# A decoder layer on eight cores: the q and g chunks consumed in between the x projection's tiles

## The chip, the cores and the metric

One Trainium2 chip, all eight of its NeuronCores. Each core runs the same program and computes 64 of the 512 rows of the output. The metric is the device time of one execution in microseconds (us), taken on the slowest core. There is no traffic between the cores: what all 512 rows need (the recurrence over time, the keys and values) each core computes for itself.

The engines are named as in the profile: PE (TensorE, matmuls), PEld (its weight loads), DVE (VectorE), ACT (ScalarE), POOL (GpSimd), SP (SyncE, which here only issues transfers).

## The reference, cut to what matters

```python
def hybrid_mixer(hn, w_in, conv_w, conv_b, w_rgate, b_rgate, w_igate, b_igate, lru_lambda, ...):
    proj = hn @ w_in                       # 512 x 2048 by 2048 x 5120
    q, k, v, x_lru, g_lru = split(proj)    # 1024 columns each
    y_attn = stick_breaking_attention(heads(q), heads(k), heads(v))
    xc = causal_depthwise_conv(x_lru, conv_w, conv_b)
    h = rg_lru(xc, ...)                    # per block of 128 channels, see below
    y_lru = h * gelu(g_lru)
    return concatenate([rmsnorm(y_attn), rmsnorm(y_lru)]) @ w_out

def rg_lru(x, ...):                        # h_t = a_t h_{t-1} + sqrt(1 - a_t^2) (i_t x_t)
    r = sigmoid(block_diag_linear(x, w_rgate, b_rgate))
    i = sigmoid(block_diag_linear(x, w_igate, b_igate))
    log_a = LRU_C * r * log_sigmoid(lru_lambda)
    a, mult = exp(log_a), sqrt(-expm1(2 * log_a))
    return associative_scan(combine, (a, mult * (i * x)))

x = x + rmsnorm(hybrid_mixer(rmsnorm(x), ...))
x = x + rmsnorm((silu(hn @ w_gate) * (hn @ w_up)) @ w_down)    # hn = rmsnorm(x), 11 groups of 512
```

All data is float32. Where all 512 rows enter a product (x_lru, the scores, the attention's weights) the kernel writes each factor as a high and a low fp32r part and makes three products of them; the products of a core's own 64 rows are made in plain fp32.

## The kernel before, in words

**Weights as a stream.** All weights and activations arrive in chunks of 1 MB (128 partitions x 2048 floats). A list `plan` (L69 to L100) gives their order, and SP issues one transfer for each in exactly this order (L328 to L335). They go into 21 slots: a ring of 9, 8 of `late`, 2 of `spare` and 2 of `wide`; the last 12 can be used only once the data that lives there has been used (`first_free`, L280 to L290: `spare` from the last x tile on, `late` and `wide` during the scores and the attention's weighted sums). A small planner (L291 to L304) gives each chunk the slot that is free first by the `due` times that `use` writes down; these times choose slots only, and at run time SP waits on a semaphore of the slot's former holder (`before`, L329 to L331). After the eighth chunk of the feed-forward's first group, `("gu", 7)`, SP waits for `u_made` 16 (L338), the end of the attention's weighted sums, loads the residual rows and the gain rows, and goes on with the stream.

**The first stage, around the change.** PE projects x_lru in eight tiles of 128 channels (one for each head of the recurrence), 48 matmuls each (`x_tile`, `later_tile`, L358 to L376). For each tile n, ACT and DVE first split its weight chunk (`wx_part` L644, `wx_rest` L843); ACT's part waits for `x_done` n - 1, the end of tile n - 2, whose buffer it takes over. When a tile is done:

- DVE: `conv(n)` (L857), five instructions, sets `x_out` and `xc_ready`;
- PE: `gates(n)` (L394), two fp32 products into banks 4 and 5; it waits for `xc_ready` n + 1 and for `ri_ready` 2n, the reading of the two banks by ACT;
- ACT: `gate_values(n)` (two Sigmoid), `decay(n, .)` (a Tanh and two Exp), `mult_root(n)` (Sqrt), with three loads of a function table per head;
- DVE: `recur(n)` (L875): `recur_in` after `decay`, `recur_on` after the Sqrt, with the scan; it ends in `lru_done`.

In the kernel before PE runs tile n and then gates(n - 3) at once; all of q and g (`own_rows` L404, 8 chunks of 4 matmuls each for q and for g, both accumulated in bank 6) come after the last x tile, with gates(5), (6) and (7) between them. Then come `queries_wide(0)` and `(1)` (L424; eight units of two products of q with w_k, each unit in a bank of its own; unit 4 waits for `ri_ready` 16), the turning of g after its Gelu on ACT, and `turn_wide(0)` (L443), which needs all eight units copied out by ACT (`wide_part`) and DVE (`wide_rest`).

**What follows** is 16 steps of scores, the softmax-like stretch on ACT and DVE (`suffix`, `log_weights`), 16 steps of the weighted sum, the output projection, and the feed-forward of 11 groups, each with 8 `gu` and 4 `down` chunks (L624 to L634).

Nothing reorders the work of an engine: each engine runs its instructions in the order in which they are written out, and an instruction that waits holds up all behind it.

Of the kernel before, what the change touches and what calls it, by code (L numbers as in the profile page):

```python
# [15 lines left out]
ALU = mybir.AluOpType  # L16
# [3 lines left out]
P = 128  # L20
CORES = 8
HEADS = 8
# [21 lines left out]
def decoder_layer(nc, xT, x_rows, x_own, valid, col_gains, row_gains, lru_params, gate_w, w_x, w_q, w_k, w_g,  # L44
# [26 lines left out]
    def use(kind, numbers, start, each):  # L71
        for m, n in enumerate(numbers):
            plan.append((kind, n))
            due[kind, n] = start + each * (m + 1)
# [4 lines left out]
    use("xT", [1, 2, 3], 25, 2)  # L79
    use("wx", range(2, 8), 24, 12)  # L80
    use("q", range(8), 113, 2.4)
    use("g", range(8), 136, 1.9)
    use("k", range(4), 155, 2)
    Z_START, U_START = 163, 236
    use("k", range(4, 6), Z_START + 7, 2)
# [19 lines left out]
    with ctx:  # L105
# [179 lines left out]
        for n in range(2):  # L285
            first_free[RING + 8 + n] = (x_done, HEADS)
            free_at.append(104)
        for n in range(2):
# [24 lines left out]
        def until_used(engine, *key):  # L313

            engine.wait_ge(*freed[key])
# [34 lines left out]
        def _(pe):  # L350
# [27 lines left out]
            def input_sums():  # L378

                pe.wait_ge(sum_sq_made, KT)  # L380
                pe.wait_ge(own_sq_made, 1)
                for b in range(TB):
                    pe.matmul(bank[6][:, b:b + 1], sum_sq[:, b * P:(b + 1) * P], ones[:, 0:1],
                              start=(b == 0), stop=False, skip_group_check=True)
                pe.matmul(bank[6][:, TB:TB + 1], own_sq[:, :, :].rearrange("p a n -> p (a n)"), ones[:, 0:1],
                          start=False, stop=True, skip_group_check=True).then_inc(in_sums, 1)
# [147 lines left out]
            later_tile(2)  # L534
            input_sums()
            later_tile(3, row_scales)
            gates(0)
            for n in range(4, 8):
                later_tile(n)
                gates(n - 3)  # L540
            pe.wait_ge(own_made, 1)
            pe.wait_ge(in_mean, 1)
            own_rows("q", bank[6], range(4))
            gates(5)
            own_rows("q", bank[6], range(4, 8))
            gates(6)
            pe.wait_ge(q_scaled, 1)
            turn(bank[7], q_sb, HH, q_turned)
            own_rows("g", bank[6], range(4))
            gates(7)  # L550
            own_rows("g", bank[6], range(4, 8))

            pe.wait_ge(x_out, HEADS - 1)
            pe.wait_ge(qT_ready, 1)
            queries_wide(0)
            pe.wait_ge(x_out, HEADS)
            pe.wait_ge(g_scaled, 1)
            queries_wide(1)
# [79 lines left out]
        def _(act):  # L638
# [69 lines left out]
            act.wait_ge(coef_ready, 2)  # L708
            for n in range(HEADS):
                if n + 4 < HEADS:  # L710
                    wx_part(n + 4)
                if n < HEADS - 2:
                    gate_values(n)
                    for which in range(3):
                        decay(n, which)
                    mult_root(n)

# [8 lines left out]

            gate_values(HEADS - 2)
            act.wait_ge(q_turned, 1)
            nc.scalar.activation(qT, bank[7].rearrange("p (a n) -> p a n", a=HH), ACT.Copy).then_inc(qT_ready, 1)
            for which in range(3):  # L730
                decay(HEADS - 2, which)
            mult_root(HEADS - 2)
            gate_values(HEADS - 1)
            for which in range(3):
                decay(HEADS - 1, which)
            mult_root(HEADS - 1)
            wide_part(0)
            act.wait_ge(g_scaled, 1)
            nc.scalar.activation(g_sb[:, :], g_sb[:, :], ACT.Gelu_apprx_tanh).then_inc(gelu_ready, 1)
# [96 lines left out]
        def _(dve):  # L836
# [82 lines left out]
            for n in range(2):  # L919
# [9 lines left out]
            dve.wait_ge(in_sums, 1)  # L929
            nc.vector.tensor_scalar(mean_in, bank[6][:, 0:TB + 1], 1.0 / D, EPS, ALU.mult, ALU.add)\  # L930
                .then_inc(in_mean, 1)
# [14 lines left out]

            for n in range(HEADS):
                if n + 4 < HEADS:
                    wx_rest(n + 4)
                if n == HEADS - 2:  # L950
                    until_used(dve, "q", 7)
                    nc.vector.tensor_scalar(q_sb[:, :], bank[6], rstd_own, SCALE, ALU.mult, ALU.mult)\
                        .then_inc(q_scaled, 1)
                if n + 1 < HEADS:
                    conv(n + 1)
                if n < HEADS - 2:
                    recur(n)

# [7 lines left out]

            recur(HEADS - 2)
            recur(HEADS - 1)
            wide_rest(0)
            until_used(dve, "g", 7)  # L970
            nc.vector.tensor_scalar(g_sb[:, :], bank[6], rstd_own, None, ALU.mult).then_inc(g_scaled, 1)
            wide_rest(1)
            dve.wait_ge(g_turned, 1)
            yl = yT[:, HEADS:2 * HEADS, :]
            step(nc.vector.tensor_tensor(y_raw.rearrange("p (h c) n -> p h c n", h=2),
# [242 lines left out]
```

## Time and profile before

| | |
|---|---|
| median of the runs | 687.81 us (lowest 686.82) |
| the profiled execution, its own time | 688.79 us |
| its span, first to last instruction, slowest core (core 2) | 687.0 us |
| spans of all eight cores | 678.5 to 687.0 us |
| mean granted TensorE clock | 0.936 to 0.946 |
| PE / DVE / ACT busy | 559.3 / 163.3 / 165.3 us |
| read from HBM | 208.20 MB, 304 GB/s over the span |

Times in the rows are us from the start of the span of core 2. The profiled execution took 1.8 us more than its span. An engine's busy time tells little by itself here, as the kernel has stages with different limits; the stretches and the timelines below are read one by one. A wait is given in brackets behind the instruction that ended it, with the releaser that the profile infers.

### The profile page before, as it was taken

To read this page: it belongs to the slowest core of one execution; us is meant where nothing else is said; L and a number is where in the kernel's file an instruction comes from. 1 tells how busy PE (TensorE), PEld (TensorE's weight loads), DVE (VectorE), ACT (ScalarE), POOL (GpSimd) and SP (SyncE) were. 2 spreads that over 40 slices of the span, in tenths; PEclk is the share of its full clock that TensorE was granted. 3 is DMA by queue.
4 is the path that set the end of the run, shared out by engine and by line. 5 is a ranking of instruction groups with operands and counts; after the bars stand their busy time and mean duration, and the time that the engine had idled before them with its cause. 6 is when DMAs were issued, how large, how long until landed. Compare 5 with 4: busy or idle time off the path is not lost.

```text
span 687.0 us, 6087 instructions; the slowest of 8 cores (678.5 to 687.0 us)
## 1 busy us (share of the span) xinstructions
PE 559.3 (81%) x2602; PEld 269.7 (39%) x2602; DVE 163.3 (24%) x240; ACT 165.3 (24%) x207; POOL 4.6 (1%) x21
## 2 busy tenths in 40 slices
PE   1999999998999799969999987777666656665764
PEld 0777776335694688633333322121111111111111
DVE  2876676754322611030000000000000000000001
ACT  3762876873226532310000000000000000000001
POOL 2000000000000000000000000000000000000000
PEclk9999999999999899987888888888999999999999
DMA  8996213999999999799999999999999999999991
GB/s 252 332 327 209 108 62 131 312 350 344 344 321 321 310 346 321 219 342 343 336 348 341 334 342 343 341 340 337 335 342 332 348 341 344 338 340 345 339 347 70
DMA packets 30313, 209.11 MB, mean 304 GB/s; under 512 B 4560, under 2 KB 4560, under 8 KB 4944
## 3 DMA queue, kind: packets, MB, share of 16 engines
q1 hardware_dynamic: 28816, 207.63, 89.4%
q10 hardware_dynamic: 1472, 1.11, 0.6%
q8 instruction: 20, 0.33, 0.3%
q14 instruction: 5, 0.04, 0.0%
HBM read 208.20 MB, written 0.52 MB: 304 GB/s over the span
## 4 chain that ended last, share of the span: by engine, by line
PE 47%; DMA 43%; ACT 4%; DVE 4%; issue 1%; SPq 1%; DVEq 0%; ACTq 0%
DMA late<-w_in_ffn 16%; PE z_ps L606 11%; DMA late<-w_down 10%; DMA ring<-w_in_ffn 10%; PE bank L518 5%; DMA wide<-w_in_ffn 5%; PE z_ps L354 4%; PE z_ps L356 4%; PE z_ps L355 4%; DMA ring<-xT 3%; PE bank L354 3%; PE bank L414 3%; PE bank L356 3%; PE bank L355 3%; PE bank L507 2%; PE bank L401 2%
## 5 line engine op out<-in xcount | busy, mean ns | idle before, releaser
L606 PE MATMUL z_ps<-ring,own 128*64 128x512 f32 x288 | 76.5, 665 | 22.5 <-DMA ring<-w_in_ffn 22.5
L606 PE MATMUL z_ps<-late,own 128*64 128x512 f32 x272 | 71.3, 660 | 23.1 <-DMA late<-w_in_ffn 23.1
L354 PE MATMUL z_ps<-act_hi,wx_hi 128*128 128x512 f32 x96 | 39.4, 411 | 17.2 <-DVE act_lo L851 15.4
L606 PEld LDWEIGHTS z_ps<-ring,own 128*64 128x64 f32 x288 | 20.2, 148 | 75.1 <-issue 37.7
L518 PE MATMUL bank<-late,h_sb 128*64 128x512 f32 x144 | 37.6, 645 | 14.4 <-DMA late<-w_down 13.5
L606 PEld LDWEIGHTS z_ps<-late,own 128*64 128x64 f32 x272 | 19.3, 147 | 73.3 <-issue 38.9
L821 ACT ACTIVATE silu_sb<-z_ps 128x256 f32<-128x256 f32 x6 | 2.3, 384 | 188.0 <-PE z_ps L421 188.0
L518 PE MATMUL bank<-ring,h_sb 128*64 128x512 f32 x144 | 37.4, 647 | 11.4 <-DMA ring<-w_down 11.4
L821 ACT ACTIVATE silu_sb<-bank 128x256 f32<-128x256 f32 x5 | 1.9, 384 | 167.2 <-PE bank L421 167.2
L356 PE MATMUL z_ps<-act_hi,wx_lo 128*128 128x512 f32 x96 | 38.0, 395 | 0.0
L355 PE MATMUL z_ps<-act_lo,wx_hi 128*128 128x512 f32 x96 | 37.9, 395 | 0.0
L1099 DVE TENSOR_SCALAR gu_sb<-z_ps,stat 128x512 f32<-128x512 f32 x11 | 8.3, 751 | 121.2 <-PE z_ps L606 121.2
L1102 DVE TENSOR_TENSOR h_sb<-z_ps,silu_sb 128x256 f32<-128x256 f32 x6 | 2.6, 425 | 112.5 <-ACT silu_sb L821 112.5
L1102 DVE TENSOR_TENSOR h_sb<-bank,silu_sb 128x256 f32<-128x256 f32 x5 | 2.1, 425 | 114.3 <-ACT silu_sb L821 114.3
L606 PE MATMUL z_ps<-wide,own 128*64 128x512 f32 x80 | 23.0, 703 | 6.8 <-DMA wide<-w_in_ffn 6.6
L354 PEld LDWEIGHTS z_ps<-act_hi,wx_hi 128*128 128x128 f32 x96 | 18.4, 192 | 22.7 <-issue 15.9
L354 PE MATMUL bank<-soft_hi,act_hi 128*128 128x512 f32 (+1 forms) x64 | 23.7, 370 | 3.3 <-DVE soft_lo L1030 3.3
L518 PEld LDWEIGHTS bank<-late,h_sb 128*64 128x64 f32 x144 | 9.7, 143 | 41.5 <-issue 20.4
L414 PE MATMUL bank<-ring,own 128*64 128x512 f32 x112 | 25.1, 596 | 0.0
L518 PEld LDWEIGHTS bank<-ring,h_sb 128*64 128x64 f32 x144 | 10.1, 145 | 37.9 <-issue 20.6
L354 PE MATMUL z_ps<-wq_hi,act_hi 128*128 128x512 f32 (+1 forms) x64 | 22.0, 343 | 1.0 <-DVE wq_lo L841 1.0
L356 PE MATMUL bank<-soft_hi,act_lo 128*128 128x512 f32 (+1 forms) x64 | 21.8, 341 | 0.0
(210 smaller groups left out, 777.2 us busy)
## 6 DMA issues: line engine op xcount, KB each, us to landing
ring<-w_in_ffn SPq DMA_DIRECT2D x36, 1024.0 KB, 33.6
late<-w_in_ffn SPq DMA_DIRECT2D x34, 1024.0 KB, 32.7
ring<-w_down SPq DMA_DIRECT2D x18, 1024.0 KB, 33.4
late<-w_down SPq DMA_DIRECT2D x18, 1024.0 KB, 33.1
ring<-w_out_rows SPq DMA_DIRECT2D x12, 1024.0 KB, 18.4
wide<-w_in_ffn SPq DMA_DIRECT2D x10, 1024.0 KB, 32.8
ring<-w_x SPq DMA_DIRECT2D x8, 1024.0 KB, 24.9
ring<-w_q SPq DMA_DIRECT2D x8, 1024.0 KB, 12.5
```

Source lines behind the costliest of these rows:

```text
L354: pe.matmul(ps, lh, rh, start=start, stop=False, skip_group_check=shared)
L355: pe.matmul(ps, lh, rl, start=False, stop=False, skip_group_check=shared)
L356: return pe.matmul(ps, ll, rh, start=False, stop=stop, skip_group_check=shared)
L401: mm = pe.matmul(bank[4 + g], gates_sb[:, n, g, :], xc[:, n % 2, :], start=True, stop=True)
L414: mm = pe.matmul(ps[hp * OWN:(hp + 1) * OWN, :], own[:, kt, :], w[:, at:at + NC], start=kt == 0, stop=kt == KT - 1)
L507: mm = pe.matmul(bank[7][hp * OWN:(hp + 1) * OWN, hh * P:(hh + 1) * P], uT[:, kt % 3, row:row + OWN], chunk("v", n)[:, at:at + P], start=k ...
L518: mm = pe.matmul(banks[c // 2][hp * OWN:(hp + 1) * OWN, :], lhs, chunk(kind, n)[:, c * NC:(c + 1) * NC], start=first, stop=last)
L606: mm = pe.matmul(ps[hp * OWN:(hp + 1) * OWN, :], own[:, kt, :], chunk("gu", 8 * i + n)[:, at:at + NC], start=kt == 0, stop=kt == KT - 1)
L821: nc.scalar.activation(silu_sb[:, :, :], gate, ACT.Silu).then_inc(silu_ready, 1)
L1099: nc.vector.tensor_scalar(gu_sb[:, :], bank[i % 2], rstd_ffn, None, ALU.mult).then_inc(gu_out, 1)
L1102: nc.vector.tensor_tensor(h_sb[:, i % 2, :, :], up, silu_sb[:, :, :], ALU.mult).then_inc(h_ready, 1)
```

## The change

The order of the consumption is written anew, on four engines at once.

- PE: `own_rows` of q and g run between the x tiles, in pieces of 1 to 4 chunks, q into bank 6 and g into bank 7; gates(0) to gates(6) follow sooner after their tile and have pieces of `own_rows` between them; gates(7) stands between `queries_wide(0)` and `queries_wide(1)`. The turning of q goes into bank 6 and stands ahead of tile 6. The sums of the input's squares go to bank 5.
- SP: the plan orders the chunks of q and g in between those of w_x, and the due times of the slots are new; `spare` is counted as free at 144 in place of 104.
- ACT and DVE: the heads are written out one after the other to match; on ACT `wide_part(0)` now stands ahead of head 7 and the Gelu behind it; on DVE `conv(7)` comes after `recur(6)`, and `recur(7)` between `wide_rest(0)` and `wide_rest(1)`.

The instructions themselves, their number and their shapes stay the same.

```diff
--- before.py
+++ after.py
@@ -77,11 +77,20 @@
     use("xT", [0], 24, 1)
     use("wx", [1], 12, 1)
     use("xT", [1, 2, 3], 25, 2)
-    use("wx", range(2, 8), 24, 12)
-    use("q", range(8), 113, 2.4)
-    use("g", range(8), 136, 1.9)
-    use("k", range(4), 155, 2)
-    Z_START, U_START = 163, 236
+    use("wx", [2], 35, 1)
+    use("wx", [3], 47, 1)
+    use("q", range(3), 51, 1.8)
+    use("wx", [4], 66, 1)
+    use("q", range(3, 6), 71, 1.8)
+    use("wx", [5], 82, 1)
+    use("q", [6, 7], 90, 1.8)
+    use("wx", [6], 94, 1)
+    use("g", [0], 94, 1.8)
+    use("wx", [7], 110, 1)
+    use("g", range(1, 4), 111, 1.8)
+    use("g", range(4, 8), 129, 1.8)
+    use("k", range(4), 148, 2)
+    Z_START, U_START = 157, 229
     use("k", range(4, 6), Z_START + 7, 2)
     use("k", range(6, 8), Z_START + 18, 2)
     use("xn", [0], U_START - 16, 4)
@@ -284,7 +293,7 @@
             free_at.append(Z_START + 10.5 * (u + 1) if u >= 2 else U_START + 34 + 12 * u)
         for n in range(2):
             first_free[RING + 8 + n] = (x_done, HEADS)
-            free_at.append(104)
+            free_at.append(144)
         for n in range(2):
             first_free[RING + 10 + n] = (wide_turned, 4 * (n + 3))
             free_at.append(Z_START + 27 + 11 * n)
@@ -380,9 +389,9 @@
                 pe.wait_ge(sum_sq_made, KT)
                 pe.wait_ge(own_sq_made, 1)
                 for b in range(TB):
-                    pe.matmul(bank[6][:, b:b + 1], sum_sq[:, b * P:(b + 1) * P], ones[:, 0:1],
+                    pe.matmul(bank[5][:, b:b + 1], sum_sq[:, b * P:(b + 1) * P], ones[:, 0:1],
                               start=(b == 0), stop=False, skip_group_check=True)
-                pe.matmul(bank[6][:, TB:TB + 1], own_sq[:, :, :].rearrange("p a n -> p (a n)"), ones[:, 0:1],
+                pe.matmul(bank[5][:, TB:TB + 1], own_sq[:, :, :].rearrange("p a n -> p (a n)"), ones[:, 0:1],
                           start=False, stop=True, skip_group_check=True).then_inc(in_sums, 1)
 
             def row_scales():
@@ -533,28 +542,34 @@
                 x_tile(n, range(4 * q, 4 * q + 4))
             later_tile(2)
             input_sums()
+            pe.wait_ge(own_made, 1)
+            own_rows("q", bank[6], range(3))
             later_tile(3, row_scales)
             gates(0)
-            for n in range(4, 8):
-                later_tile(n)
-                gates(n - 3)
-            pe.wait_ge(own_made, 1)
-            pe.wait_ge(in_mean, 1)
-            own_rows("q", bank[6], range(4))
+            own_rows("q", bank[6], range(3, 6))
+            gates(1)
+            later_tile(4)
+            gates(2)
+            own_rows("q", bank[6], [6, 7])
+            own_rows("g", bank[7], [0])
+            gates(3)
+            later_tile(5)
+            gates(4)
+            own_rows("g", bank[7], range(1, 4))
+            pe.wait_ge(q_scaled, 1)
+            turn(bank[6], q_sb, HH, q_turned)
+            later_tile(6)
             gates(5)
-            own_rows("q", bank[6], range(4, 8))
+            own_rows("g", bank[7], range(4, 8))
             gates(6)
-            pe.wait_ge(q_scaled, 1)
-            turn(bank[7], q_sb, HH, q_turned)
-            own_rows("g", bank[6], range(4))
-            gates(7)
-            own_rows("g", bank[6], range(4, 8))
+            later_tile(7)
 
             pe.wait_ge(x_out, HEADS - 1)
             pe.wait_ge(qT_ready, 1)
+            pe.wait_ge(g_scaled, 1)
             queries_wide(0)
+            gates(7)
             pe.wait_ge(x_out, HEADS)
-            pe.wait_ge(g_scaled, 1)
             queries_wide(1)
             pe.wait_ge(gelu_ready, 1)
             pe.wait_ge(wide_out_d, 2)
@@ -706,14 +721,26 @@
             act.wait_ge(in_mean, 1)
             nc.scalar.activation(root_in, mean_in, ACT.Sqrt).then_inc(in_root, 1)
             act.wait_ge(coef_ready, 2)
-            for n in range(HEADS):
-                if n + 4 < HEADS:
-                    wx_part(n + 4)
-                if n < HEADS - 2:
-                    gate_values(n)
-                    for which in range(3):
-                        decay(n, which)
-                    mult_root(n)
+
+            def head_values(n):
+                gate_values(n)
+                for which in range(3):
+                    decay(n, which)
+                mult_root(n)
+
+            wx_part(4)
+            head_values(0)
+            wx_part(5)
+            head_values(1)
+            wx_part(6)
+            head_values(2)
+            head_values(3)
+            wx_part(7)
+            head_values(4)
+            act.wait_ge(q_turned, 1)
+            nc.scalar.activation(qT, bank[6].rearrange("p (a n) -> p a n", a=HH), ACT.Copy).then_inc(qT_ready, 1)
+            head_values(5)
+            head_values(6)
 
             def wide_part(dc):
                 if dc >= 2:
@@ -724,17 +751,8 @@
                     copy_high(wide[:, dc % 2, hh, :], unit_bank(unit), wide_out_a)
 
 
-            gate_values(HEADS - 2)
-            act.wait_ge(q_turned, 1)
-            nc.scalar.activation(qT, bank[7].rearrange("p (a n) -> p a n", a=HH), ACT.Copy).then_inc(qT_ready, 1)
-            for which in range(3):
-                decay(HEADS - 2, which)
-            mult_root(HEADS - 2)
-            gate_values(HEADS - 1)
-            for which in range(3):
-                decay(HEADS - 1, which)
-            mult_root(HEADS - 1)
             wide_part(0)
+            head_values(7)
             act.wait_ge(g_scaled, 1)
             nc.scalar.activation(g_sb[:, :], g_sb[:, :], ACT.Gelu_apprx_tanh).then_inc(gelu_ready, 1)
             wide_part(1)
@@ -927,7 +945,7 @@
             step(nc.vector.tensor_scalar(neg2, pos, -2.0, None, ALU.mult))
             nc.vector.tensor_scalar(neg, pos, -1.0, None, ALU.mult).then_inc(coef_ready, 1)
             dve.wait_ge(in_sums, 1)
-            nc.vector.tensor_scalar(mean_in, bank[6][:, 0:TB + 1], 1.0 / D, EPS, ALU.mult, ALU.add)\
+            nc.vector.tensor_scalar(mean_in, bank[5][:, 0:TB + 1], 1.0 / D, EPS, ALU.mult, ALU.add)\
                 .then_inc(in_mean, 1)
             dve.wait_ge(in_root, 1)
             step(nc.vector.reciprocal(rstd_in, root_in))
@@ -944,17 +962,29 @@
             dve.wait_ge(coef_ready, 2)
             conv(0)
 
-            for n in range(HEADS):
-                if n + 4 < HEADS:
-                    wx_rest(n + 4)
-                if n == HEADS - 2:
-                    until_used(dve, "q", 7)
-                    nc.vector.tensor_scalar(q_sb[:, :], bank[6], rstd_own, SCALE, ALU.mult, ALU.mult)\
-                        .then_inc(q_scaled, 1)
+            def head(n):
                 if n + 1 < HEADS:
                     conv(n + 1)
-                if n < HEADS - 2:
-                    recur(n)
+                recur(n)
+
+            wx_rest(4)
+            head(0)
+            wx_rest(5)
+            head(1)
+            wx_rest(6)
+            head(2)
+            until_used(dve, "q", 7)
+            nc.vector.tensor_scalar(q_sb[:, :], bank[6], rstd_own, SCALE, ALU.mult, ALU.mult)\
+                .then_inc(q_scaled, 1)
+            head(3)
+            wx_rest(7)
+            head(4)
+            head(5)
+            until_used(dve, "g", 7)
+            dve.wait_ge(q_turned, 1)
+            nc.vector.tensor_scalar(g_sb[:, :], bank[7], rstd_own, None, ALU.mult).then_inc(g_scaled, 1)
+            recur(6)
+            conv(7)
 
             def wide_rest(dc):
                 if dc >= 2:
@@ -964,13 +994,11 @@
                     dve.wait_ge(wide_made, unit + 1)
                     nc.vector.tensor_copy(wide[:, dc % 2, hh, :], unit_bank(unit)).then_inc(wide_out_d, 1)
 
-            recur(HEADS - 2)
+            wide_rest(0)
             recur(HEADS - 1)
-            wide_rest(0)
-            until_used(dve, "g", 7)
-            nc.vector.tensor_scalar(g_sb[:, :], bank[6], rstd_own, None, ALU.mult).then_inc(g_scaled, 1)
             wide_rest(1)
             dve.wait_ge(g_turned, 1)
+            dve.wait_ge(lru_done, HEADS)
             yl = yT[:, HEADS:2 * HEADS, :]
             step(nc.vector.tensor_tensor(y_raw.rearrange("p (h c) n -> p h c n", h=2),
                                          h_own[:, :, :].rearrange("p (h c) n -> p h c n", h=2),
```

## Rows read from the trace of the kernel before

**Rows 1.** Page, part 2: GB/s moved in each of 40 slices of 17.2 us

```profile
GB/s 252 332 327 209 108 62 131 312 350 344 344 321 321 310 346 321 219 342 343 336 348 341 334 342 343 341 340 337 335 342 332 348 341 344 338 340 345 339 347 70
```

**Rows 2.** Chain of waits, its last part: start us, length us, what

```profile
395.91 35.40 DMA late<-w_down
```

**Rows 3.** Stretches: length, busy us per engine, PEclk, DMA share, GB/s

```profile
137.00:164.00 27.00, 24.37 (x112) 8.58 (x108) 14.83 (x25) 18.64 (x24) 0.00 (x0) 1.00 1.00 347
164.00:208.00 44.00, 43.87 (x273) 35.76 (x274) 13.13 (x20) 10.77 (x18) 0.00 (x0) 1.00 0.98 334
396.00:687.00 291.00, 194.80 (x770) 51.37 (x766) 12.37 (x22) 6.43 (x16) 0.00 (x0) 0.94 0.95 325
```

**Rows 4.** Timeline of SP's queue: start us, us, line, transfers issued

```profile
261.24 8.59 SPq L335 DMA_DIRECT2D late<-w_in_ffn  x4
281.67 0.33 SPq L339 DMA_DIRECT2D resid<-x_own  x1
```

**Rows 5.** Stretches around that issue, same columns as rows 3

```profile
280.00:283.00 3.00, 3.00 (x37) 2.81 (x37) 0.00 (x0) 0.69 (x1) 0.00 (x0) 1.00 0.00 0
283.00:286.00 3.00, 1.57 (x18) 1.25 (x14) 0.76 (x2) 2.39 (x4) 0.00 (x0) 1.00 0.95 276
```

**Rows 6.** Waits of PE, 27 to 164 us: total us, times, longest

```profile
PE bank L421 <- DVE q_sb L952: 0.7, 1, 0.7
```

**Rows 7.** Timeline of PE: start us, us, line, out<-in, count, wait

```profile
77.61 1.88 PE L401 MATMUL bank<-xc,gates_sb 128*128 128x512 f32 x4
...
117.36 7.09 PE L414 MATMUL bank<-ring,own 128*64 128x512 f32 x32
...
157.56 3.65 PE L438 MATMUL bank<-ring,yT 128*64 128x512 f32 x16 [1.50 <-issue]
...
162.09 1.06 PE L453 MATMUL bank<-ident,wide 128*128 128x128 f32 x8 [0.29 <-DVE wide L965]
...
164.13 0.50 PE L354 MATMUL z_ps<-wq_hi,act_hi 128*128 128x512 f32 x1 [0.98 <-DVE wq_lo L841]
```

**Rows 8.** Timeline of ACT: head 0 with a table load, and the Gelu

```profile
66.88 0.69 ACT L668 ACTIVATE r_t<-bank,prm 128x512 f32<-128x512 f32 x1 [10.13 <-PE bank L401]
...
71.57 1.28 ACT L680 ACT_TABLE_LOAD   x1
...
72.87 0.63 ACT L680 ACTIVATE v_t<-v_t 128x512 f32<-128x512 f32 x1
...
73.40 1.90 ACT L642 ACTIVATE wx_hi<-ring 128x2048 fp32r<-128x2048 f32 x1
...
157.50 0.63 ACT L739 ACTIVATE q_sb<-q_sb 128x512 f32<-128x512 f32 x1 [0.34 <-DVE q_sb L971]
```

**Rows 9.** Timeline of DVE: conv 0 to recurrence 0, and two later copies

```profile
60.60 0.69 DVE L861 TENSOR_TENSOR xs<-z_ps,row_scale 128x512 f32<-128x512 f32 x1
...
64.14 2.29 DVE L841 TENSOR_TENSOR wx_lo<-ring,wx_hi 128x2048 fp32r<-128x2048 f32 x1
...
75.58 0.22 DVE L895 COPY h_own<-t_t 128x64 f32<-128x64 f32 x1
...
154.48 0.68 DVE L965 COPY wide<-z_ps 128x512 f32<-128x512 f32 x1
...
163.39 1.29 DVE L841 TENSOR_TENSOR wq_lo<-bank,wq_hi 128x512 fp32r<-128x512 f32 x2
```

**Rows 10.** Short stretches around PE's gaps, same columns as rows 3

```profile
226.00:228.00 2.00, 0.89 (x8) 0.68 (x6) 1.87 (x5) 0.80 (x2) 0.00 (x0) 1.00 1.04 246
...
228.00:230.00 2.00, 0.52 (x2) 0.49 (x3) 1.38 (x3) 1.58 (x3) 0.00 (x0) 1.00 0.81 262
...
231.00:232.00 1.00, 0.81 (x3) 0.82 (x3) 0.29 (x2) 0.97 (x3) 0.00 (x0) 0.50 1.06 360
...
236.00:237.00 1.00, 1.00 (x6) 1.00 (x6) 0.96 (x3) 0.00 (x0) 0.00 (x0) 0.50 1.01 320
...
237.00:238.00 1.00, 1.00 (x15) 0.87 (x16) 1.00 (x1) 0.56 (x1) 0.00 (x0) 0.96 1.05 311
```


## The prediction

> **What bounds the kernel now.** I read the page's slices first. The transfers [rows 1] run at 310 to 350 GB/s from the eighth slice to the end, but for one slice, and have a hole of 209, 108, 62 and 131 GB/s in slices 4 to 7, between 52 and 120 us: the ring is full of q chunks that nobody uses yet. The change fills this hole, so the question is who needs those bytes. The chain of waits ends in transfers: from 395.9 us on it goes through the feed-forward's chunks [rows 2], while PE is busy for only 194.8 of the last 291 us [rows 3]. So the end comes when the stream's last chunk has landed. The stream in turn does not run freely: SP's queue issues the last chunk of the first feed-forward group by 269.8 us and then stands until 281.67 us [rows 4], where the wait for the end of the weighted sums (L338) lets it go. By then the transfers had run dry: a share of 0.00 in the 3 us before, 0.95 right after [rows 5]. From there the stream is full, so **the end is 281.67 us plus a fixed amount of transfers**, and the change moves the end by exactly what it moves the end of the weighted sums. Bytes fetched earlier only make the dry stretch longer.
>
> Up to there PE and serial chains set the pace. PE is busy 24.4 of 27 us in 137 to 164 and 43.9 of 44 us in the scores [rows 3]; its waits in the first stage are 0.7 us for the scaled q [rows 6], 1.5 us ahead of `queries_wide(1)`, 0.3 us and 0.98 us ahead of the first turning and the first scores [rows 7]. That is 3.5 us in all. The first scores start at 164.13 us, and from there to 281.67 us the order of work is unchanged. So I need one number: when the scores begin after the change.
>
> **The change part by part.** No instruction is added, removed or reshaped, so moving work between x tiles costs PE nothing by itself; what can cost is a wait that the new order makes.
>
> *Up to the last x tile.* Chunks: the first 16 transfers take the same slots in the same order of release as before, only with q0 to q5 ahead of w_x 4 and 5, and later w_x chunks have 10 us and more in hand (w_x 7 takes the slot of w_x 4, free at about 71 us, and is wanted at about 110). I cost the stream at nothing; its cover is the hole, and without it each late chunk would stop PE for up to one chunk, 3.1 us at 340 GB/s. Gates: gates(3) waits for conv(3), which on DVE stands behind the split of w_x 6, and that waits for ACT's copy, which waits for the end of tile 4. That is 1.9 us of copy [rows 8], 2.2 us of split and 3.6 us of conv (64.14 to 66.4 and 60.60 to 64.2) [rows 9], 7.7 us; PE has beside it gates(2), 1.8 us, and three chunks, 5.3 us (a quarter of 7.0 each) [rows 7], 7.1 us. With the hand-overs I take a wait of 0.8 us. The same sum for the other heads leaves 2 us or more to spare. What is taken away: 0.7 us (q is now turned long after it is scaled) and 1.5 us.
>
> So the last x tile ends, on the clock of before, at 161.2 us (end of `queries_wide(1)`, 157.56 + 3.65) minus 2.2 us of waits, minus what now stands behind that tile (twice 3.6 us of queries and 1.8 us of gates(7) [rows 7]), plus 0.8: T = 150.8 us. Turning q and scaling g lie beside other work: g's last chunk is used one tile, 11 us, ahead.
>
> *Behind the last x tile.* Here the change puts into series what was not. Before, head 7's gates had half of g behind them and its recurrence ran beside PE. Now:
> - conv(7) on DVE starts at T and takes 3.6 us [rows 9]; PE has `queries_wide(0)` beside it, 3.6 us: no wait;
> - gates(7) and the hand-over to ACT, 1.9 us [rows 7]: ACT starts head 7 at T + 5.5;
> - `queries_wide(1)` reuses banks 4 and 5 and waits for both Sigmoids, 1.3 us; it ends at T + 10.4;
> - head 7 from its first Sigmoid to its `lru_done` takes 8.9 us (66.88 [rows 8] to 75.80 [rows 9]): T + 14.4. On DVE `wide_rest(1)` is queued behind it, two copies of 0.68 us [rows 9]: T + 15.8;
> - the Gelu is queued on ACT behind head 7's Sqrt: 6.6 us from the first Sigmoid (to 73.50), a table load of 1.28 and 0.63 us [rows 8], T + 14.0; the turning of g waits for it, 3.6 us of idle PE, and ACT's own two copies end at T + 15.2;
> - `turn_wide(0)` waits for all copies, T + 15.8, and from it to the first scores it took 2.04 us (162.09 to 164.13) [rows 7].
>
> The scores begin at T + 17.8 = 168.6 us, **4.5 us later than the 164.13 of before**. Counted the other way, PE's waits are 0.8 + 1.3 + 3.6 + 1.1 + 1.0 = 7.8 us in place of 3.5: 4.3 us, the same within rounding.
>
> The Trainium skill, page "ScalarE: Activation LUTs", section "What ACT_TABLE_LOAD costs", gives a switch of function tables 1283 ns for the load and another 1380 ns of drain. The row has the load from 71.57 to 72.85 and the Sqrt at 72.87 [rows 8], so I take 1.3 us; by the page's figure the Exp and the Sqrt of head 7 would add 2.8 us and make it 7.3.
>
> *The clock of PE.* Before, PE was busy for 0.89 and 0.52 of two stretches of 2 us each, and from 231 to 237 us its granted clock was 0.50, that is 1.2 GHz in place of 2.4, back at 0.96 in the next [rows 10] (six rows of 1 us; the first and the last are shown). Where it was busy 1.57 of 3 us it kept 1.00 [rows 5]. Behind the change PE works about 1.6 us in the 7.3 us between 161.3 and 168.6. I expect a fall there. Bounds: nothing, if it comes and goes within the gap or not at all, up to 3 us, if all of some 6 us at half speed falls on scores (half of that time is lost). I take 1.5 us, nearer to the middle because part of it must fall into the gap. The skill's page "TensorE: Matmul & The Clock Gate", Part 1, says that the clock halves after idleness and returns with activity; the rows agree.
>
> **Sum:** 4.5 + 1.5 = 6.0 us on the profiled execution's 688.8, 694.8 us. The median of the runs stands 1.0 us below that execution: **693.8 us**.
>
> **The rivals.**
> 1. *The serial tail, and no fall of the clock* (or one inside the gap): 687.8 + 4.5 = 692.3. For it: the fall in rows 10 began some 3 us into the idleness, and could pass within 7 us of it.
> 2. *Not slower: head 7 is hidden.* If the way from the end of the last tile to the first scores takes less than 13.3 us in place of 17.8, it decides nothing; with all of 7.8 us of waits gone but the 0.8 and 1.0, PE is 1.7 us earlier: 686.1. For it: all waits that the profile shows before are removed or moved. Against it: head 0's 8.9 us are all instructions of ACT and DVE with table loads between them, not waiting.
> 3. *No change.* If the stream, not L338, set the restart, PE's shift up to a few us would vanish: 687.8. Against it: share 0.00 ahead of the restart [rows 5].
> 4. *Slower by more:* chunks of w_x land late behind q and stop several tiles; five stops of one chunk give 15 us, 709 with the tail. Against it: the hole [rows 1].
>
> **How the numbers follow.** Forecast 0.50, rival 1 0.24, rival 2 0.14, rival 3 0.08, rival 4 and the unforeseen 0.04. The predicted time is the forecast's. Its own range is 692 to 697; the range takes in rival 1 and most of rival 2, and above it the whole 3 us of clock and 1.5 us for hand-overs: 686 to 698. A measurement of this kernel tells 2% from no change, 674 and 702 us: faster by over 2% 0.01, within 0.96, slower by over 2% 0.03.
>
> **What would show it.** In the changed kernel's timeline: PE waiting for the Gelu (L421) 3 to 4 us and for a wide copy 1 us; ACT's first Sigmoid of head 7 about 5.5 us behind the last x tile; first scores near 168.6; the resid transfer (L339) some 6 us later than 281.67; a longer dry stretch ahead of it; granted clock 0.50 for some us after 164; slices 4 to 7 fuller. I am wrong if the scores start before 165, if the end moves without L339, or if PE waits for a DMA ahead of 150 us.

## The result: 1% slower, by the way that head 7 takes to the scores

| | before | changed |
|---|---|---|
| median of the runs beside each other | 687.31 us | 695.00 us |
| ratio, 95% interval | | 1.0104 (1.0088 to 1.0120) |
| span of the slowest core, profiled execution | 687.0 us | 693.3 us |
| mean over the eight cores: first scores begin | 164.0 us | 170.2 us |
| the same: the transfer behind the wait at L338 is issued | 280.9 us | 289.1 us |
| the same: span | 683.9 us | 691.0 us |

Forecast were 693.8 us and 6.0 us of loss. The medians take in three executions of over 720 us, which the ratio leaves out; the ratio is 7.1 us on 687.3. The means over the cores are taken from the same timelines as the rows, one row of each core; I use them because the cores differ by 2 to 3 us in when their first x tiles begin.

The page of the changed kernel, part 2 (40 slices, now of 17.3 us), beside [rows 1]:

```profile
PE   1999999996999799979999987777666676666664
...
PEclk9999999998999899997888888888999999999998
...
GB/s 251 333 330 333 251 230 155 240 230 312 129 178 281 322 335 342 241 320 343 347 348 346 319 339 346 347 346 324 341 348 346 346 326 345 345 344 348 329 343 88
```

The hole of slices 4 to 7 (209, 108, 62, 131) has been filled to 333, 251, 230 and 155. New thin slices stand at 129 and 178, between 173 and 208 us: the chunks that came early have the slots full, and SP waits for them to be used. Slices 8 and 9, from 121 to 156 us, are thinner too, 240 and 230 for 312 and 350 before. From 225 us on the stream looks as before. One stretch on core 0 (length, busy us of each engine with count, PEclk, DMA share, GB/s):

```profile
175.00:180.00 5.00, 5.00 (x32) 3.32 (x32) 0.80 (x2) 1.19 (x2) 0.00 (x0) 1.00 0.00 0
```

PE's waits, 27 to 175 us, core 0, the slowest (us in total, times, longest), beside [rows 6, 7]:

```profile
PE bank L430 <- ACT q_sb L757: 3.5, 1, 3.5
PE bank L447 <- ACT i_t L683: 1.4, 1, 1.4
PE z_ps L363 <- DVE wx_lo L859: 1.2, 1, 1.2
PE bank L410 <- DVE xc L885: 0.9, 1, 0.9
PE bank L462 <- DVE wide L995: 0.7, 1, 0.7
PE z_ps L363 <- DVE wq_lo L859: 0.6, 1, 0.6
```

But for the 1.2 us at the start of tile 2, which the kernel before has too, these are the five waits of the prediction's count: for the Gelu, for head 7's Sigmoids, for conv(3), for the wide copies and for wq_lo. They come to 7.1 us, against 3.5 before.

The same stretch in the timelines of PE, then ACT, DVE and SP (start us, us, engine, line, operation, count, and in brackets the idle time and its releaser):

```profile
151.23 2.79 PE L447 MATMUL z_ps<-ring,yT 128*64 128x512 f32 x12
...
155.03 1.98 PE L410 MATMUL bank<-xc,gates_sb 128*128 128x512 f32 x4
158.46 3.65 PE L447 MATMUL bank<-ring,yT 128*64 128x512 f32 x16 [1.45 <-ACT i_t L683]
165.66 0.95 PE L430 MATMUL bank<-ident,q_sb 128*128 128x128 f32 x4 [3.54 <-ACT q_sb L757]
167.31 1.94 PE L462 MATMUL bank<-ident,wide 128*128 128x128 f32 x8 [0.70 <-DVE wide L995]
169.81 0.79 PE L363 MATMUL z_ps<-wq_hi,act_hi 128*128 128x512 f32 x1 [0.56 <-DVE wq_lo L859]
```

```profile
157.05 0.69 ACT L683 ACTIVATE r_t<-bank,prm 128x512 f32<-128x512 f32 x1 [1.08 <-PE bank L410]
...
163.03 0.63 ACT L695 ACTIVATE v_t<-v_t 128x512 f32<-128x512 f32 x1
163.68 1.28 ACT L757 ACT_TABLE_LOAD   x1
164.97 0.63 ACT L757 ACTIVATE q_sb<-q_sb 128x512 f32<-128x512 f32 x1
```

```profile
165.75 0.22 DVE L913 COPY h_own<-t_t 128x64 f32<-128x64 f32 x1
165.88 1.28 DVE L995 COPY wide<-bank 128x512 f32<-128x512 f32 x2
```

```profile
268.36 8.75 SPq L344 DMA_DIRECT2D late<-w_in_ffn  x4
288.79 0.33 SPq L348 DMA_DIRECT2D resid<-x_own  x1
```

The last x tile ends at about 151.2 us. ACT starts head 7 at 157.05, the recurrence ends at 165.97, 8.9 us later as in [rows 8, 9], DVE's two copies stand right behind it, and PE turns at 167.31. Between 162.1 and 165.66 PE has nothing that it may do. What that does to its clock is in the stretches:

```profile
162.00:164.00 2.00, 0.12 (x2) 0.00 (x0) 1.45 (x4) 1.97 (x3) 0.00 (x0) 1.00 1.00 307
...
166.00:168.00 2.00, 1.29 (x7) 0.93 (x6) 1.97 (x4) 0.57 (x2) 0.00 (x0) 0.50 0.95 315
168.00:170.00 2.00, 1.44 (x7) 1.04 (x6) 1.26 (x3) 1.20 (x2) 0.00 (x0) 0.50 0.89 319
170.00:172.00 2.00, 2.00 (x6) 1.71 (x7) 0.61 (x1) 0.00 (x0) 0.00 (x0) 0.50 1.02 393
172.00:174.00 2.00, 2.00 (x14) 1.96 (x13) 0.00 (x0) 0.22 (x1) 0.00 (x0) 0.82 0.65 266
```

The turnings before the scores take 1.94 us in place of 1.06, the first product of the scores 0.79 where it took 0.50 [rows 7], and then the clock is back. All eight cores show such a fall between 160 and 180 us, none of the kernel before does. The Trainium skill, page "TensorE: Matmul & The Clock Gate", Part 1, has idleness halve the clock and activity restore it, and the trace agrees.

### The profile page after: what moved, and what is told of

The parts are those of the page before. It is cut to its first block, busy times and chain, and to the rows that moved or that the text cites. A ratio compares the mean times of both kernels' runs of the same rounds, so it can differ in the third digit from the quotient of the medians.

```text
span 693.3 us, 6089 instructions; the slowest of 8 cores (687.9 to 693.3 us)
## 1 busy us (share of the span) xinstructions
PE 563.0 (81%) x2602; PEld 271.7 (39%) x2602; DVE 163.3 (24%) x240; ACT 165.4 (24%) x207; POOL 4.6 (1%) x21
## 4 chain that ended last, share of the span: by engine, by line
DMA 46%; PE 42%; DVE 6%; ACT 4%; SPq 1%; issue 1%; DVEq 0%; ACTq 0%
DMA late<-w_down 14%; DMA late<-w_in_ffn 10%; DMA ring<-w_in_ffn 10%; DMA ring<-w_down 9%; PE z_ps L621 8%; PE bank L527 4%; PE z_ps L363 4%; PE z_ps L365 4%; PE z_ps L364 4%; DMA ring<-xT 3%; PE bank L423 3%; PE bank L363 3%; PE bank L365 3%; PE bank L364 3%; PE bank L516 2%; PE bank L410 2%
## 5 line engine op out<-in xcount | busy, mean ns | idle before, releaser
L1127 DVE TENSOR_SCALAR gu_sb<-z_ps,stat 128x512 f32<-128x512 f32 x11 | 8.3, 751 | 117.2 <-PE z_ps L621 117.2
L1130 DVE TENSOR_TENSOR h_sb<-bank,silu_sb 128x256 f32<-128x256 f32 x5 | 2.1, 425 | 117.6 <-ACT silu_sb L839 117.6
L423 PE MATMUL bank<-ring,own 128*64 128x512 f32 x128 | 28.6, 596 | 0.0
L527 PE MATMUL bank<-ring,yT 128*64 128x512 f32 x112 | 24.4, 593 | 0.0
```

The costliest lines, as they stand in the source:

```text
L423: mm = pe.matmul(ps[hp * OWN:(hp + 1) * OWN, :], own[:, kt, :], w[:, at:at + NC], start=kt == 0, stop=kt == KT - 1)
L527: mm = pe.matmul(banks[c // 2][hp * OWN:(hp + 1) * OWN, :], lhs, chunk(kind, n)[:, c * NC:(c + 1) * NC], start=first, stop=last)
L1127: nc.vector.tensor_scalar(gu_sb[:, :], bank[i % 2], rstd_ffn, None, ALU.mult).then_inc(gu_out, 1)
L1130: nc.vector.tensor_tensor(h_sb[:, i % 2, :, :], up, silu_sb[:, :, :], ALU.mult).then_inc(h_ready, 1)
```

## The experiments

Three theories stood against each other. **A:** the loss is the serial tail (gates(7), head 7, DVE's copies behind it), with the clock on top, and whatever moves the wait at L338 moves the end. **B:** the tail's one large wait, the Gelu, is what holds PE. **C:** spreading q and g over the x tiles costs by itself. Each run was timed in five rounds beside the kernel before. The four columns of times (us) are means over the eight cores of the profiled execution: the first scores, the transfer behind the wait at L338, the time between the two, and from that transfer to the end of the span. The last column counts the cores whose clock falls to 0.50 around the start of the scores.

| kernel | ratio, 95% interval | scores begin | L338 passed | between | to the end | falls |
|---|---|---|---|---|---|---|
| before | 1 | 164.0 | 280.9 | 116.9 | 403.0 | 0 |
| changed | 1.0104 (1.0088 to 1.0120) | 170.2 | 289.1 | 118.9 | 401.9 | 8 |
| c1_after | 1.0117 (1.0098 to 1.0136) | 169.1 | 288.1 | 119.0 | 404.4 | 8 |
| e1_gelu_first | 1.0112 (1.0084 to 1.0140) | 169.7 | 288.6 | 118.9 | 402.6 | 8 |
| e3_fill | 1.0090 (1.0061 to 1.0119) | 169.5 | 287.1 | 117.6 | 403.4 | 3 |
| e9_fill_again | 1.0085 (1.0068 to 1.0101) | 169.8 | 287.3 | 117.6 | 403.0 | 3 |
| e2_head7_late | 1.0020 (1.0004 to 1.0036) | 165.2 | 282.4 | 117.2 | 403.8 | 0 |
| e4_hold_g | 0.9999 (0.9982 to 1.0015) | 164.1 | 281.1 | 116.9 | 403.9 | 0 |
| e8_after_resid | 1.0094 (1.0080 to 1.0107) | 169.8 | 288.6 | 118.7 | 401.4 | 8 |
| e10_resid_again | 1.0100 (1.0076 to 1.0124) | 170.2 | 289.0 | 118.8 | 401.4 | 8 |
| e5_before_resid | 0.9963 (0.9947 to 0.9979) | 163.5 | 280.5 | 117.1 | 399.9 | 0 |
| e6_best | 0.9959 (0.9947 to 0.9972) | 162.5 | 279.5 | 117.0 | 400.3 | 0 |
| e7_late_all | 0.9959 (0.9944 to 0.9975) | 162.8 | 280.0 | 117.2 | 400.2 | 0 |

### The Gelu moved: e1_gelu_first

```diff
 # ACT
+            act.wait_ge(g_scaled, 1)
+            nc.scalar.activation(g_sb[:, :], g_sb[:, :], ACT.Gelu_apprx_tanh).then_inc(gelu_ready, 1)
             wide_part(0)
             head_values(7)
-            act.wait_ge(g_scaled, 1)
-            nc.scalar.activation(g_sb[:, :], g_sb[:, :], ACT.Gelu_apprx_tanh).then_inc(gelu_ready, 1)
             wide_part(1)
```

> The changed kernel with one move on ACT: the Gelu stands ahead of wide_part(0) in place of behind head 7. The profile puts PE's longest new wait (3.5 us) down to the Gelu. Theory A (head 7 in series, the wide copies behind it): the turning of g is early, but turn_wide(0) still waits for DVE's copies, which stand behind recur(7); scores begin near 169.8 us as before this edit, the wait moves to L462 and grows to about 5 us, the time stays at 1.0104 of the kernel before (1.009 to 1.012). Rival B (the Gelu itself is what holds PE): scores begin 3.5 us sooner, the ratio falls to 1.005.

Core 1, the slowest, PE's timeline:

```profile
159.40 3.65 PE L447 MATMUL bank<-ring,yT 128*64 128x512 f32 x16 [1.45 <-ACT i_t L683]
162.99 0.66 PE L430 MATMUL bank<-ident,q_sb 128*128 128x128 f32 x4
168.25 1.94 PE L462 MATMUL bank<-ident,wide 128*128 128x128 f32 x8 [4.60 <-DVE wide L995]
```

The wait of 3.5 us for the Gelu is gone without a trace, and one of 4.6 us for DVE's wide copies stands in its place. The ratio is where it was. B falls: the line with the longest wait was not the one that set the end of the gap.

### Head 7 off the way: e2_head7_late

```diff
 # ACT, with the Gelu first as above
             wide_part(0)
-            head_values(7)
+            gate_values(7)
             wide_part(1)
 ...                                        # in the loop over the score steps kt
+                if kt == 1: decay(7, 0)
+                if kt == 4: decay(7, 1); decay(7, 2)
+                if kt == 8: mult_root(7)
 # DVE
             wide_rest(0)
-            recur(HEADS - 1)
             wide_rest(1)
 ...                                        # in the loop over the score steps
+                if kt == 5: recur_in(7)
+                if kt == 9: recur_on(7)
+                if kt == 11: lru_gated()           # y_raw and yT from h_own and the turned g
```

> The changed kernel with head 7 taken off the way to the scores: on ACT the Gelu first, then gate_values(7), wide_part(1), and the Tanh, the two Exp and the Sqrt of head 7 in single pieces among the score steps; on DVE both wide_rest ahead of recur(7), which also goes among the score steps. Theory A: PE's waits behind the last x tile fall from 7.1 us to about 2.5 (1.4 for the Sigmoids, 1 for wq_lo), scores begin near 164, no fall of the clock between 150 and 175 us, L338 is let go near 282 us, ratio 0.998 to 1.002. Rival C (the pieces between the x tiles cost the time, by the stream or by contention, not the tail): the ratio stays above 1.007.

Core 7, the slowest, PE's waits behind the last x tile (up to there 2.5 us for tile 2 and 0.9 us for conv(3)):

```profile
PE bank L447 <- ACT i_t L683: 1.4, 1, 1.4
PE z_ps L363 <- DVE wq_lo L866: 1.0, 1, 1.0
PE bank L462 <- DVE wide L1002: 0.3, 1, 0.3
```

The scores begin at 165.2, 5.0 us sooner than in the changed kernel and 1.2 us later than I had expected; no core's clock falls; the ratio is 1.0020. All pieces between the x tiles are still there. So nearly the whole loss is in the way of head 7 and its consequence, as A has it, and C falls as its main cause.

### Four chunks held back: e4_hold_g

```diff
 # PE
             later_tile(6)
             gates(5)
-            own_rows("g", bank[7], range(4, 8))
-            gates(6)
-            later_tile(7)
+            later_tile(7, lambda: gates(6))
+            own_rows("g", bank[7], [4, 5])
+            gates(7)
+            own_rows("g", bank[7], [6, 7])
 ...
             queries_wide(0)
-            gates(7)
             pe.wait_ge(x_out, HEADS)
             queries_wide(1)
 # also PE: the wait for g_scaled goes from ahead of queries_wide(0) to its unit 3
 # ACT: head_values(7) ahead of wide_part(0); DVE: conv(7) ahead of recur(6), recur(7) ahead of wide_rest(0)
```

> The changed kernel with one part undone: the last four chunks of g are held back behind the last x tile, two on either side of gates(7), which stands ahead of queries_wide(0); gates(6) goes to the middle of tile 7, conv(7) ahead of recur(6), wide_part(0) and wide_rest(0) behind head 7. All the rest of the change stays: q and twelve of the sixteen chunks are consumed between the x tiles. Theory A: head 7 has 3.5 us of g and both queries_wide beside it; no wait for the Gelu or a wide copy over 0.5 us; scores begin near 163.5 (before: 164.1); no fall of the clock there; ratio 0.997 to 1.001. Rival C (interleaving costs by itself): above 1.005, with the waits of the x stage grown.

Core 6, the slowest, PE's waits from 27 to 178 us:

```profile
PE z_ps L363 <- DVE wx_lo L860: 2.9, 1, 2.9
PE z_ps L363 <- DVE wq_lo L860: 1.0, 1, 1.0
PE bank L410 <- DVE xc L886: 0.9, 1, 0.9
PE bank L464 <- DVE wide L996: 0.6, 1, 0.6
PE bank L430 <- DVE wide L996: 0.4, 1, 0.4
```

Behind tile 2's start there are 2.9 us of waits, and the scores begin at 164.1 as a mean, as in the kernel before. With twelve of sixteen chunks between the x tiles and the hole filled, the time is that of the kernel before to 0.2%. So spreading the chunks costs nothing and bytes fetched early bring nothing beyond the 0.2% either way of the interval. One could hide the other only if both were of one size; L338, passed at 281.1 us for 280.9, gives no sign of it. With e2_head7_late this bears out A: what the original tail had, and the change gave up, was work of PE beside head 7.

### The clock alone: e3_fill, c1_after, e9_fill_again

```diff
 # PE
             queries_wide(1)
+            pe.wait_ge(wide_out_a, 1)
+            for n in range(4):
+                pe.matmul(bank[0], ident[:, :], own[:, 0:8, :].rearrange("p a n -> p (a n)"), start=True, stop=True)
             pe.wait_ge(gelu_ready, 1)
```

> The changed kernel with four more fp32 products of 128x512 (0.86 us each) written into a PSUM bank that is free, between queries_wide(1) and the wait for the Gelu: PE is busy in its longest gap and nothing else changes. Theory A with the clock: no 0.50 between 160 and 180 us on any core, the two turnings and the first score steps at full speed, scores begin 0.3 to 0.5 us sooner, L338 is let go 1.5 to 2.5 us sooner than in the changed kernel (288 to 290 us), ratio 1.007 to 1.008. If the clock costs nothing (the tail alone is the loss): 1.0104 as it is.

> The changed kernel itself once more, as the yardstick beside the next two on one chip, since the stream's rate differs by some 0.5% between chips (342 and 340 GB/s in the traces so far). 1.009 to 1.0115 of the kernel before.

> e3_fill again, now beside the changed kernel. Theory A with the clock: L338 is let go 1.5 to 2 us sooner as a mean over the cores, the ratio is 0.002 to 0.003 below c1_after's. If the fall of the clock costs no time at the end: the same ratio as c1_after.

e3_fill, core 2, the slowest, PE's timeline and then two stretches:

```profile
164.20 3.70 PE L576 MATMUL z_ps<-own,ident 128*128 128x512 f32 x8
167.81 0.66 PE L430 MATMUL bank<-ident,q_sb 128*128 128x128 f32 x4
169.47 1.06 PE L462 MATMUL bank<-ident,wide 128*128 128x128 f32 x8 [1.00 <-DVE wide L998]
```

```profile
168.00:170.00 2.00, 1.00 (x9) 0.79 (x9) 1.97 (x5) 0.73 (x2) 0.00 (x0) 1.00 1.14 332
170.00:172.00 2.00, 1.02 (x7) 0.74 (x6) 1.88 (x3) 1.09 (x2) 0.00 (x0) 1.00 0.84 287
```

Products that nobody reads, in a gap that stays as long as it was, keep the clock at 1.00 on this core and on four others, and shorten the fall on the other three to one of 3.4 us. I had expected no fall on any core. From the first scores to L338 it takes 117.6 us in place of 119.0, and 116.9 to 117.2 in the kernels without a fall. Core by core this time follows the length of the fall. These are the means over the cores of all the profiles in the table:

| fall | cores | first scores to L338 |
|---|---|---|
| some 10 us, in the changed kernel (twice), e1, e8 and e10 | 18 | 119.4 |
| some 6.8 us, in the same five profiles | 22 | 118.4 |
| some 3.4 us, in e3 and e9 | 6 | 118.0 |
| none, in e3 and e9 | 10 | 117.3 |
| none, in the six other kernels | 48 | 117.1 |

e3_fill alone could not be told from the changed kernel by its time. Beside c1_after on one chip e9_fill_again is 0.0032 lower (1.0085 against 1.0117; the intervals overlap by 0.0003), 2.2 us. So the fall costs 1.4 us or more, up to the 2.0 us between 118.9 and 116.9. The turnings cost another 0.5 us: from the start of `queries_wide(0)` to the first scores it takes 18.1 us with the fill and 18.6 without (means of eight cores).

### The restart of the stream: e5_before_resid, e8_after_resid, e10_resid_again

```diff
 # SP; e5 in the kernel before, e8 and e10 in the changed one
-                if key == ("gu", 7):
+                if key == ("gu", 9):
                     sp.wait_ge(u_made, KT)
```

> The kernel before with one edit: SP waits for u_made 16 and loads the residual and gain rows behind gu chunk 9 in place of behind gu chunk 7. The slots of gu 8 and 9 come free at about 273 and 279.5 us, so both go out ahead of the wait. Theory A (the end is the restart of the stream plus a fixed amount of transfers): the dry stretch of 2 to 3 us ahead of 281.7 us is filled, the two chunks (6 us of stream) are done or under way when L338 lets go, and the end comes 2 to 3 us sooner with scores and the weighted sums where they were: ratio 0.996 to 0.997. Rival 3 (something else sets the end, as PE from 308 to 396 us): ratio 1.000.

> The same edit in the changed kernel, whose stream is ahead by the chunks that went into the hole. Theory A: those chunks ahead bring nothing of their own, so the gain is that of the dry stretch alone, as in the kernel before: 2 to 3 us, ratio 1.006 to 1.008 against the kernel before, beside 1.0104 without the edit. If the filled hole has a value that the wait at L338 hid, the gain here is larger than in the kernel before by more than 1 us.

> e8_after_resid again, now beside the changed kernel. The traces so far have 0.9 MB more transferred by 320 us with this edit, 2.7 us of stream at 340 GB/s. Theory A: 0.0025 to 0.004 below c1_after. If under 0.0015, part of what was filled is given back behind 320 us.

e5_before_resid, core 0, the slowest, beside [rows 4, 5]: SP's queue, then the transfers' share:

```profile
273.41 6.65 SPq L335 DMA_DIRECT2D ring<-w_in_ffn  x2
281.86 0.33 SPq L339 DMA_DIRECT2D resid<-x_own  x1
```

```profile
278.00:280.00 2.00, 2.00 (x24) 1.65 (x23) 0.00 (x0) 0.69 (x1) 0.00 (x0) 1.00 0.98 328
280.00:282.00 2.00, 2.00 (x16) 1.77 (x16) 0.00 (x0) 0.14 (x1) 0.00 (x0) 1.00 1.04 356
```

Two chunks go out ahead of the wait, the stretch whose share was 0.00 is full, and the kernel before becomes 0.37% faster (0.9947 to 0.9979), 2.5 us, with nothing changed on any compute engine. That shows what ties the end: in the eight kernels whose wait is behind gu 7 (the first eight rows of the table, however early or late they pass it, 280.9 to 289.1 us) the rest takes 401.9 to 404.4 us; in the five with the edit 399.9 to 401.4. The spread within the eight is no property of the order: the changed kernel alone takes 401.9 in one profile and 404.4 in the other.

In the changed kernel the gain is smaller than I expected: 0.0017 beside c1_after, with intervals that overlap, and 1.0094 in e8_after_resid, above the 1.006 to 1.008 of the expectation. The share ahead of the wait is full there too. Whether part of it is given back behind 320 us or the difference is noise stays open. That the chunks fetched early have a hidden value is not supported: the gain would have had to be larger here, not smaller.

### Both repairs together: e6_best and e7_late_all

```diff
 # e6: e4_hold_g and the edit of e5; e7: e2_head7_late and the edit of e5; and in both
             own_rows("q", bank[6], [6, 7])
-            own_rows("g", bank[7], [0])
+            own_rows("g", bank[7], [0, 1])
             gates(3)
 ...
-            own_rows("g", bank[7], range(1, 4))
+            own_rows("g", bank[7], [2, 3])
 # e7 also: banks of units 4 to 7 in the order 3, 6, 4, 5, the wait for head 7's Sigmoids at unit 6
```

> e4_hold_g with two edits more: a second chunk of g goes ahead of gates(3), so that PE has 7.0 us in place of 5.3 beside the copy, the split and conv(3), and the residual and gain rows are loaded behind gu chunk 9. Theory A: the wait of 0.9 us at gates(3) goes, scores begin 0.9 us sooner than in e4_hold_g, the restart's dry stretch goes (2 to 3 us): 3 to 4 us off the kernel before, ratio 0.9945 to 0.996. If gates(3) only shifts its wait to another head, 0.996 to 0.997.

> e2_head7_late with three edits more: the two of e6_best, and the banks of units 4 to 7 swapped so that the two that reuse the gates' banks come last and the wait for head 7's Sigmoids (1.4 us) lies beside two units of work. Theory A: PE's waits from gates(3) to the first scores fall from 3.6 us to about 1.3, scores begin near 163, ratio 0.994 to 0.996. If the Tanh, Exp and Sqrt among the score steps cost PE there (a wq_hi that comes late), the scores last over 45 us and the ratio is above 0.998.

e6_best, core 3, the slowest, PE's waits from 27 to 175 us:

```profile
PE z_ps L363 <- DVE wx_lo L860: 1.5, 1, 1.5
PE z_ps L363 <- DVE wq_lo L860: 1.0, 1, 1.0
PE bank L464 <- DVE wide L996: 0.6, 1, 0.6
PE bank L430 <- DVE wide L996: 0.3, 1, 0.3
```

The wait of 0.9 us for conv(3) is gone, which confirms its cause (three chunks were 0.9 us too few), and the scores begin at 162.5, 1.6 us sooner than in e4_hold_g. Both kernels beat the kernel before by 0.41%, but that is hardly more than the 0.37% of e5_before_resid, which has the old order of work, though PE is 1.0 us (e6) and 0.5 us (e7) ahead of it at L338. With the dry stretch filled the transfers' share is 0.94 and more from 205 us on and 1.00 around the wait, so PE should no longer set the restart, and the tie of the end to L338 should hold only as long as the stream runs dry ahead of it. That is argued and not shown, as the intervals are wider than the difference. I had expected the two gains to add up, to 0.9945 at best.

## Why the prediction was right, and where it was off

- **What bounds the kernel: shown.** The end moved with L338 (8.2 us there, 7.1 us in the mean span), and e5_before_resid moved the end without touching PE. By exactly as much it did not move: the rest took 1.1 us less than in the kernel before. The stream ran at 341.4 GB/s there and at 342.4 in the changed kernel (320 to 640 us), which is 0.9 us over that stretch. A chunk fetched early was worth nothing that e4_hold_g could show.
- **"Bytes fetched earlier only make the dry stretch longer": wrong.** From 5 us ahead of L338 to 5 us behind it the transfer engines were idle for 3.8 us in both kernels (mean of eight cores). The surplus was spent earlier: with the slots full, SP waited for them again and again between 170 and 205 us, where the transfers' share (mean of eight cores) fell to 0.03 in one stretch of 5 us. It made no difference to the time.
- **Up to the last x tile: right.** The wait for conv(3) was 0.9 us for 0.8, and no chunk of q or w_x beyond tile 2 was waited for. The tile ended at 151.2 for 150.8 on the slowest core, and at 151.65 for 150.7 in the mean. That 0.9 us of the mean differs between profiles of one kernel: c1_after, the same order, has 150.55. The cause of the wait for conv(3) was shown by e6_best.
- **Behind the last x tile: right in its order, a little short.** The waits were 1.4, 3.5, 0.7 and 0.6 us for 1.3, 3.6, 1.1 and 1.0; ACT started head 7 at T + 5.9 in place of 5.5, as each hand-over took some 0.2 us more; the scores began 18.6 us behind the start of `queries_wide(0)` for 17.8, on all eight cores, of which 0.5 us is the clock. That the copies behind head 7, not the Gelu, end the gap was shown by e1_gelu_first, and that head 7 makes the loss by e2_head7_late and e4_hold_g.
- **The clock: the fall was forecast, its price under-sized.** I took 1.5 us because part of the fall should lie in the gap. It came at about 166 us on core 0, close to the end of the gap, and lasted 6.8 us or more on every core, so most of it met work: up to 2.0 us on the scores and 0.5 us on the turnings. This term was 1.0 us too small.
- **The sum was nearer than its terms.** At L338 the loss was 8.2 us in the mean, for 6.0: 1.0 from the clock, 0.3 from the hand-overs, 0.9 from where the last tile ended. Behind L338 1.1 us of it came back, most of that with the faster stream of the profile, which no step had forecast. That the total was only 1.1 us short is in part luck.
- **The rivals.** Rival 1 (no fall) did not happen on any core. Rival 2 (head 7 hidden) is refuted here, and e4_hold_g shows what it needs: 3.5 us of PE's work between gates(7) and the queries. Rival 3 (no tie to L338) is wrong for this kernel; once the dry stretch is filled it may hold (argued with e6_best). Of rival 4 (late chunks) there is no sign in the waits behind tile 2.

## What to carry to other kernels

When work is moved forward to fill an idle resource, look at what it was hiding where it stood: here g's chunks covered the latency of the last head (two on either side of its gates were enough), and the last iteration of a pipeline has no successor to hide it. Follow every engine's queue to the end of a gap and not only to its longest named wait: the removal of the 3.5 us for the Gelu gave nothing, as the copies behind the recurrence ended later still. And ask what a transfer queue that issues in order waits for: one wait put two chunks later gave more than all the rearrangement of the compute.

## What the runs showed that I had not expected

Four products that nobody reads, 3.7 us of them in a gap that PE had to stand through anyway, bought back about 2 us (1.4 and 0.5 us in the traces, 0.0032 of the ratio), by keeping the clock up for the work behind the gap. And the stream itself ran at 341.4 and 342.4 GB/s in the profiles of the kernel before and the changed kernel, and at 339.6 to 340.5 in the eleven others (mean of eight cores, 320 to 640 us). From 342 to 340 is 1.9 us over that stretch; a change of this size needs its yardstick beside it.
